# A hybrid encoder block on one core: router rows turned from h, and the p projection moved into the router's gap

## The chip, the cores and the metric

The kernel runs on one core of one Trainium2 chip. Its engines are PE (matrix products), DVE (vector), ACT (activation), POOL, and SP, which here only issues transfers; ACT and POOL issue some too. Transfers run on 16 DMA engines. The metric is the device time of one execution in microseconds.

## The reference

One layer over 512 tokens of 1024 channels: a mixer (pooling and a state-space scan, then `w_out`), a mixture of experts, and a gate on a projection of a second input `p`.

```python
h = h + jnp.concatenate([a, s], axis=-1) @ w_out[i]
h = h + hierarchical_moe(rmsnorm(h, g_ffn[i]), router_grp_w[i], router_grp_b[i], ...)
gate = jax.nn.sigmoid(rmsnorm(h, g_ple[i]) @ ple_gate_w[i] + ple_gate_b[i])
h = h + gate * (p[i] @ ple_proj_w[i])
return rmsnorm(h, g_final)
```

In `hierarchical_moe` every token takes the best of 4 groups by 4 logits and the two best of that group's 8 experts by 8 logits, all computed from the normalised row. An expert has three matrices of 1024 x 256 (gate, up, down), 1 MB each in f32; 32 experts are 96 MB. `p` is 512 x 256, its projection 256 x 1024.

## The kernel before, in words

Each engine runs a list of instructions written out by hand, with semaphores between them. Tokens lie in four tiles of 128 rows; a tile's 1024 columns are two halves of 512, so `h` has eight halves n = 0 to 7.

**Mixer's end and router.** PE adds the second part of `w_out` to each half (`wout(n, n, range(4, 8))`, 8 instructions in the trace, since an f32 matmul is run in two passes). DVE's `residual` adds it to `h`. ACT squares and sums the tile and takes the root; DVE's `norm` inverts it and writes the normalised rows to `zbuf`, columns permuted. POOL stores `h` to `h_d` and these rows to `v_d`. PE's `turned` turns a tile of `zbuf` (8 transposes), DVE scales it by the gain `g_ffn` into `ut`, PE's `logits` multiplies by the 36 router columns `rw` and adds the bias with one more matmul. A chain of small DVE instructions then picks experts; PE's `rank` (a triangular matmul) and `table` (8 matmuls of a one-hot) turn the picks into lists of rows.

**Experts.** Each expert takes up to 64 rows. POOL's `gather(q)` fetches the rows of experts 2q and 2q+1 from `v_d` by an indirect transfer into `moe`; PE's `x_rows` turns them, DVE's `x_out` scales them, `gu_step(e)` computes gate and up, ACT's `silu(e)` and DVE's `hidden` combine them, `h_step` turns the result, `down_step` multiplies by the third matrix, and POOL scatters the rows to `pairs_d`.

**Weights.** SP issues 96 loads of 1 MB, called pieces 0 to 95: piece 3e is gate of expert e, 3e+1 its up, 3e+2 its down. `place(p)` puts piece p into buffer p modulo 22; the buffers are parts of `ring`, `big`, `zbuf`, `h` and `ut` and come free one by one as the mixer and the router finish:

```python
sp.wait_ge(cat_done, NB)      # then pieces 6 to 11
sp.wait_ge(wo1_ps, 2 * NT)    # then 12 to 15
sp.wait_ge(v_stored, 16 * NT) # then 16, 17
sp.wait_ge(h_stored, 16 * NT) # then 18, 19
sp.wait_ge(slot_done, 1)      # then 20, 21
sp.wait_ge(gu_ps if k < 2 else dn_ps, e + 1)
```

The last line stands before each further piece, with e and k taken from p - 22.

**Tail.** After the experts PE turns `p` (8 transposes), ACT copies it out, PE makes eight projection halves (`proj(n)`, 4 instructions in the trace each), ACT copies each to `zbuf`. POOL's `moe_done` tells that all scatters have landed; SP then loads the pairs of tiles 0 to 3, with the second half of the gate's weights behind the first. DVE's `combine(t)` adds a tile's pairs to `h`, PE's `turned_h` turns it, DVE scales it, PE's `gate(n)` multiplies by the gate's weights (16 instructions in the trace a half), and bias, sigmoid, product with the projection, norm and store follow.

Of the kernel before, what the change touches and what calls it, by code (L numbers as in the profile page):

```python
# [26 lines left out]
ALU = mybir.AluOpType  # L27
# [106 lines left out]
def build(nc, A, out):  # L134
    ctx = ExitStack()
    with ctx:
# [20 lines left out]
        vec = sb("vec", 24 + 20)  # L157
# [16 lines left out]
        V_MIX, V_FFN, V_PLE, V_POOL, V_D, V_GLU = 0, 8, 36, 24, 28, 32  # L174
# [50 lines left out]
        h_d = scratch("h_d", [T, DM])  # L225
        tbl_d = scratch("tbl_d", [T * NE, 1], I32)
# [10 lines left out]
        h_stored, h_back = sem("h_stored"), sem("h_back")  # L237
# [57 lines left out]
        PP_BANK = (0, 2, 6, 7)  # L295
# [11 lines left out]
        E_PPW, E_PIN, E_PPT = 10 * PIECE, 11 * PIECE, 11 * PIECE + NT * DPLE  # L307
# [37 lines left out]
        def _(sp):  # L345
# [15 lines left out]
            for n, name in enumerate(("pool_scale", "ssm_d", "glu_b")):  # L361
# [3 lines left out]
            sp.dma_start(at(vrow, (12, 20), 0, [[1, P]]), dr(A["g_ple"], 0, [[P, KC], [1, P]])).then_inc(ld_vec, 16)  # L365
            sp.dma_start(at(big, ALL, KC * DP, [[DP, KC], [1, DP]]),
# [6 lines left out]
                         dr(A["router_grp_w"], 0, [[KC * NG, P], [NG, KC], [1, NG]])).then_inc(ld_poolw, 16)  # L373
            for g in range(NG):
                sp.dma_start(at(rw, ALL, NG + g * NEG, [[NG + NE, KC], [1, NEG]]),
                             dr(A["router_exp_w"], g * DM * NEG, [[KC * NEG, P], [NEG, KC], [1, NEG]])
                             ).then_inc(ld_poolw, 16)
            sp.dma_start(at(rbias, (0, 1), 0, [[1, NG]]), dr(A["router_grp_b"], 0, [[NG, 1], [1, NG]])
                         ).then_inc(ld_poolw, 16)
            sp.dma_start(at(rbias, (0, 1), NG, [[1, NE]]), dr(A["router_exp_b"], 0, [[NE, 1], [1, NE]])  # L380
# [37 lines left out]
            for p in range(4, 6):  # L418
                weights(sp, p)
            sp.wait_ge(cat_done, NB)  # L420
# [6 lines left out]
            sp.wait_ge(turned_ps, 1 + NT)  # L427
            for p in range(16, 18):
                weights(sp, p)
            sp.wait_ge(h_stored, 16 * NT)  # L430
# [20 lines left out]
            with sp.Else():  # L451
# [3 lines left out]
            sp.dma_start(at(ring, ALL, E_PIN, [[DPLE, NT], [1, DPLE]]),  # L455
                         dr(A["p"], 0, [[DPLE, P], [P * DPLE, NT], [1, DPLE]])).then_inc(ld_ppw, 16)
            sp.dma_start(at(ring, ALL, E_PPW, [[DM, 2], [1, DM]]),
                         dr(A["ple_proj_w"], 0, [[DM, P], [P * DM, 2], [1, DM]])).then_inc(ld_ppw, 16)

# [31 lines left out]
        def _(act):  # L491
# [67 lines left out]
            act.activation(at(vec, ALL, V_POOL, [[1, 20]]), bank[6][:, 0:20], ACT.Copy).then_inc(vec_done, 1)  # L559
# [105 lines left out]
            for t in range(NT):  # L665
# [4 lines left out]
                               bias=at(small, ALL, S_EPS, [[1, 1]]), scale=1.0 / DM).then_inc(rms_root, 1)  # L670

# [3 lines left out]
                           ).then_inc(ex_done, 1)  # L675
            act.wait_ge(df_done, 1)
# [3 lines left out]
            warm(6, ACT.Silu)  # L680

# [30 lines left out]
            act.wait_ge(ppt_ps, 1)  # L712
            for j in range(2):
                copy(at(ring, ALL, E_PPT + j * T, [[1, T]]), bank[1 + 2 * j][:, :], ppt_sb)
            for n in range(2 * NT):
                act.wait_ge(pp_ps, n + 1)
                copy(at(zbuf, ALL, n * 512, [[1, 512]]), bank[PP_BANK[n % 4]][:, :], pp_done)
# [46 lines left out]
        def _(dve):  # L764
# [207 lines left out]
            def residual(t):  # L972
                for n in (2 * t, 2 * t + 1):
                    dve.wait_ge(wo1_ps, n + 1)
                    hv = at(h, ALL, n * 512, [[1, 512]])
                    tt(hv, bank[n][:, :], hv, ALU.add).then_inc(h_done, 1)
# [828 lines left out]
```

## Time and profile before

| | us |
|---|---|
| median of 3 runs | 551.66 (548.49 to 551.7) |
| the profiled execution | 548.74 |
| its span | 546.8 |

| engine | busy us | share of the span |
|---|---|---|
| PE | 478.1 | 87% |
| DVE | 235.0 | 43% |
| POOL | 161.1 | 29% |
| ACT | 151.5 | 28% |

The span is what the profiler recorded from first to last instruction. The 16 DMA engines moved 147.04 MB at a mean of 269 GB/s, and the mean granted clock of PE was 0.948 of full speed. The shares are means over stages that have different limits, so each stage has to be read by itself.

### The profile page before, as it was taken

The page shows a single profiled execution, that of the slowest core. Times are in us where ns is not written, and L with a number is a line of the kernel's source. Part 1 is how long each engine was busy: PE and PEld are TensorE (multiplying, and loading weights), DVE is VectorE, ACT ScalarE, POOL GpSimd, SP SyncE. Part 2 cuts the span into 40 slices and gives each one's busy share as a digit, 9 for nine tenths or more (in the row PEclk, how much of TensorE's full clock was granted, in tenths as well). Part 3 has the DMA queues.
Part 4 walks back from the last instruction along what each step waited for, and adds up shares of the span by engine and source line. Part 5 has one row for each costly group of instructions (what it writes and reads, how often), then busy time and mean ns, then how long its engine had stood idle before and what let it go on. Part 6 is the DMA issues. An engine that isn't in the chain of part 4 may idle for free.

```text
span 546.8 us, 7009 instructions
## 1 busy us (share of the span) xinstructions
PE 478.1 (87%) x2649; PEld 273.5 (50%) x2649; DVE 235.0 (43%) x647; ACT 151.5 (28%) x249; POOL 161.1 (29%) x143
## 2 busy tenths in 40 slices
PE   3799999969999995389999999978696878989994
PEld 3355776524754465355555555544354454444441
DVE  4899988998032366322222222211221111253534
ACT  6334344445342231001111111101111102332464
POOL 1069999923220120102222222302212112001350
PEclk9899999979999998569999999989989989999997
DMA  8864200697275988858999999999999999680011
GB/s 306 161 152 90 48 0 2 191 119 189 75 299 223 400 311 342 340 224 336 421 417 420 418 416 420 420 420 417 422 419 418 421 398 363 245 341 1 0 77 77
DMA packets 57006, 147.04 MB, mean 269 GB/s; under 512 B 27480, under 2 KB 32620, under 8 KB 44172
## 3 DMA queue, kind: packets, MB, share of 16 engines
q1 hardware_dynamic: 50524, 133.89, 66.2%
q0 software_dynamic: 6048, 12.66, 6.1%
q8 instruction: 21, 0.34, 0.3%
q14 instruction: 13, 0.11, 0.1%
q10 hardware_dynamic: 400, 0.04, 0.1%
HBM read 138.67 MB, written 16.29 MB: 283 GB/s over the span
## 4 chain that ended last, share of the span: by engine, by line
PE 80%; DMA 6%; DVE 5%; issue 5%; ACT 2%; POOL 1%; SPq 0%; DVEq 0%; POOLq 0%
PE bank L1412 73%; DMA moe<-v_d,gidx_all 4%; PE bank L1669 3%; PE bank L1487 1%; PE bank L1683 1%; DMA h<-in_x_dram 1%; DVE ut L768 1%; DVE ring L768 1%; PE bank L1615 1%; DVE moe L768 1%; PE bank L1767 1%; DVE moe L784 1%; DVE ut L812 0%; POOL zbuf L1315 0%; DVE ut L1019 0%
## 5 line engine op out<-in xcount | busy, mean ns | idle before, releaser
L1412 PE MATMUL bank<-ring,moe 128*64 128x256 f32 (+3 forms) x1000 | 134.2, 400 | 12.8 <-issue 9.3
L1412 PEld LDWEIGHTS bank<-ring,moe 128*64 128x64 f32 (+1 forms) x1000 | 81.8, 149 | 49.2 <-issue 25.9
L1345 POOL DMA_INDIRECT pairs_d<-moe,sidx_all x32 | 31.9, 997 | 179.3 <-ACT moe L494 113.7
L768 DVE TENSOR_TENSOR vrow<-moe,bank 64x128 f32<-64x128 f32 x64 | 18.6, 291 | 138.0 <-ACT moe L685 137.0
L1412 PE MATMUL bank<-ut,big 128*128 128x512 f32 x128 | 59.1, 611 | 3.8 <-ACT ut L506 3.8
L1412 PE MATMUL bank<-big,ut 128*128 128x512 f32 x128 | 58.8, 619 | 0.9 <-ACT ut L624 0.9
L685 ACT ACTIVATE moe<-bank 64x256 f32<-64x256 f32 x32 | 12.1, 377 | 169.4 <-PE bank L1412 169.4
L1412 PE MATMUL bank<-ring,ut 128*128 128x512 f32 x128 | 55.7, 593 | 1.0 <-DVE ut L768 1.0
L494 ACT ACTIVATE moe<-bank 128x512 f32<-128x512 f32 x56 | 32.6, 598 | 70.7 <-PE bank L1412 60.4
L1412 PEld LDWEIGHTS bank<-big,ut 128*128 128x128 f32 x128 | 25.2, 199 | 32.8 <-issue 32.5
L768 DVE TENSOR_TENSOR ring<-ring,bank 128x64 f32<-128x64 f32 (+1 forms) x142 | 39.5, 278 | 2.8
L1412 PE MATMUL bank<-big,moe 128*64 128x256 f32 (+1 forms) x216 | 36.2, 430 | 4.6 <-issue 2.6
L1412 PEld LDWEIGHTS bank<-ut,big 128*128 128x128 f32 x128 | 24.0, 195 | 30.2 <-issue 26.2
L1412 PEld LDWEIGHTS bank<-ring,ut 128*128 128x128 f32 x128 | 24.0, 190 | 29.9 <-issue 29.9
L768 DVE TENSOR_TENSOR bank<-bank,ring 128x64 f32<-128x64 f32 (+1 forms) x142 | 35.2, 287 | 3.2 <-PE bank L1487 0.4
L1412 PE MATMUL bank<-zbuf,moe 128*64 128x256 f32 (+2 forms) x112 | 27.7, 498 | 7.1 <-issue 3.6
L1412 PE MATMUL bank<-ring 128*64 128x128 f32 (+1 forms) x128 | 31.7, 435 | 1.2 <-ACT ring L494 1.2
L1412 PEld LDWEIGHTS bank<-big,moe 128*64 128x64 f32 x216 | 20.0, 140 | 14.3 <-issue 5.8
L768 DVE TENSOR_TENSOR moe<-bank,vec 128x512 f32<-128x512 f32 x32 | 20.6, 687 | 14.4 <-PE bank L1669 14.4
L1340 POOL DMA_INDIRECT moe<-v_d,gidx_all x16 | 16.6, 1040 | 30.2 <-DVE sidx_all L1089 21.4
L1412 PEld LDWEIGHTS bank<-ring 128*64 128x64 f32 (+1 forms) x128 | 15.5, 163 | 16.6 <-issue 14.9
L1669 PE MATMUL bank<-cst,moe 128*128 128x128 f32 x128 | 17.7, 283 | 6.6 <-DMA moe<-v_d,gidx_all 6.6
(171 smaller groups left out, 551.5 us busy)
## 6 DMA issues: line engine op xcount, KB each, us to landing
ring<-in_exp_w_up_dram SPq DMA_DIRECT2D x19, 1024.0 KB
ring<-in_exp_w_down_dram SPq DMA_DIRECT2D x19, 1024.0 KB, 14.5
ring<-in_exp_w_gate_dram SPq DMA_DIRECT2D x18, 1024.0 KB
big<-in_exp_w_gate_dram SPq DMA_DIRECT2D x6, 1024.0 KB
big<-in_exp_w_up_dram SPq DMA_DIRECT2D x5, 1024.0 KB
big<-in_exp_w_down_dram SPq DMA_DIRECT2D x5, 1024.0 KB, 30.2
big<-in_w_in_dram SPq DMA_DIRECT2D x2, 2048.0 KB, 11.4
big<-in_w_out_dram SPq DMA_DIRECT2D x2, 2048.0 KB, 11.8
```

What stands on the lines that cost most here:

```text
L494: act.activation(o, i, ACT.Copy).then_inc(signal, 1)
L685: act.activation(at(moe, (0, CAP), M_SG, [[1, DE]]), at(bank[1 + e % 2], (0, CAP), 0, [[1, DE]]), ACT.Silu).then_inc(sg_sb, 1)
L768: return dve.tensor_tensor(o, a, b, op)
L784: return dve.tensor_scalar(at(dst, ALL, base + t * DM, [[1, P], [P, KC]]), at(h, ALL, t * DM, [[KC, P], [1, KC]]), at(small, ALL, col + t, ...
L1340: pool.indirect_dma_start(at(moe, ALL, M_XG + k * DM, [[1, DM]]), None, v_d, bass.IndirectOffsetOnAxis(ap=index, axis=0), bounds_check=T - ...
L1345: pool.indirect_dma_start(pairs, bass.IndirectOffsetOnAxis(ap=index, axis=0), at(moe, ALL, M_Y + k * 512, [[1, 512]]), None, bounds_check= ...
L1412: return pe.matmul(o, a, b, start=start, stop=stop, skip_group_check=loose)
L1487: last = pe.transpose(bank[B_WT + ri][:, (g % 4) * P:(g % 4 + 1) * P], rv(R_W + ri * 1024 + g * P, P), ident)
L1615: last = pe.transpose(bank[2 * t + j // 4][:, (j % 4) * P:(j % 4 + 1) * P], at(src, ALL, base + t * DM + j * P, [[1, P]]), ident)
L1669: last = pe.transpose(bank[j // 4 * 6][:, (j % 4) * P:(j % 4 + 1) * P], at(moe, ALL, M_XG + k * DM + j * P, [[1, P]]), ident)
L1683: return pe.transpose(bank[3][:, 0:P], vrow[:, :], ident)
L1767: last = pe.transpose(bank[2 * t + n][:, (j % 4) * P:(j % 4 + 1) * P], at(h, ALL, t * DM + j * P, [[1, P]]), ident)
```

## The change

Three parts.

1. `turned` takes tiles of `h` itself. The logits are multiplied by the inverse root of the row after the matmul, in the same DVE instruction that adds the bias (`rbias` now holds the bias on all partitions). The router's weights are loaded in the natural order of columns, and a second copy of `g_ffn` in that order (`V_FB`) scales the turned tile. The normalised rows are still stored to `v_d` for the gathers, but ACT writes them. `w_out` groups, turns and logits are interleaved in another order.
2. `p` and `ple_proj_w` are loaded into `moe` before the `cat_done` wait. `p` is turned after the last `w_out` group, and the eight projections stand around `rank` and `table`. ACT copies each half to one of two buffers in `moe` and stores it to a new tensor `pp_d` in memory. The first gate and up waits for the eighth copy, ACT's first silu for all stores. After the experts, SP loads `pp_d` back into `zbuf` behind the pairs of tile 1.
3. Turned rows of the experts are handed over in halves: PE signals after 4 transposes, DVE scales that half, and `gate_up` of the even expert waits for each half where it uses it.

```diff
@@ loads (SP)
             sp.wait_ge(yt_ps, NB)
             for p in range(4, 6):
                 weights(sp, p)
+            sp.dma_start(at(moe, ALL, M_PIN, [[DPLE, NT], [1, DPLE]]),
+                         dr(A["p"], 0, [[DPLE, P], [P * DPLE, NT], [1, DPLE]])).then_inc(ld_ppw, 16)
+            sp.dma_start(at(moe, ALL, M_PPW, [[DM, 2], [1, DM]]),
+                         dr(A["ple_proj_w"], 0, [[DM, P], [P * DM, 2], [1, DM]])).then_inc(ld_ppw, 16)
             sp.wait_ge(cat_done, NB)
...
                 if t == 0:
                     load_gate(1, ld_wple1)
+                if t == 1:
+                    sp.dma_start(at(zbuf, ALL, 0, [[DM, NT], [1, DM]]),
+                                 dr(pp_d, 0, [[DM, P], [P * DM, NT], [1, DM]])).then_inc(ld_pp, 16)
@@ ACT
+                if t == NT - 1:
+                    act.wait_ge(ppt_ps, 1)
+                    for j in range(2):
+                        copy(at(moe, ALL, M_PPT + j * T, [[1, T]]), bank[1 + 2 * j][:, :], ppt_sb)
+                act.wait_ge(rstd_done, NT + t + 1)
+                act.activation(at(zbuf, ALL, t * DM, [[1, P], [P, KC]]), at(h, ALL, t * DM, [[KC, P], [1, KC]]),
+                               ACT.Copy, scale=at(small, ALL, S_RS2 + t, [[1, 1]])).then_inc(v_done, 1)
+
+            def pp_out(n):
+
+                act.wait_ge(pp_ps, n + 1)
+                least(act, pp_stored[n % 2], 16 * (n // 2))
+                here = at(moe, ALL, M_PO + n % 2 * 512, [[1, 512]])
+                copy(here, bank[PP_BANK[n % 4]][:, :], pp_done)
+                act.wait_ge(pp_done, n + 1)
+                act.dma_start(dr(pp_d, n // 2 * P * DM + n % 2 * 512, [[DM, P], [1, 512]]), here
+                              ).then_inc(pp_stored[n % 2], 16)
...
             warm(6, ACT.Silu)
+            for n in range(2, 2 * NT):
+                pp_out(n)
+            for k in range(2):
+                act.wait_ge(pp_stored[k], 16 * NT)
@@ DVE
-                dve.tensor_copy(tt_l, bank[2 * t][:, 0:36]).then_inc(logit_sb, 1)
+                dve.scalar_tensor_tensor(at(logit, ALL, t * 36, [[1, 36]]), bank[2 * t][:, 0:36],
+                                         at(small, ALL, S_RS2 + t, [[1, 1]]), rbias[:, :], ALU.mult, ALU.add
+                                         ).then_inc(logit_sb, 1)
@@ POOL
-            pool.wait_ge(idx_done, 3)
+            pool.wait_ge(idx_done, 2)
...
             gather(0)
             gather(1)
+            pool.wait_ge(idx_done, 3)
@@ PE
+            pe.wait_ge(ppt_sb, 2)
+            for n in range(3):
+                proj(n)
+            pe.wait_ge(logit_sb, NT)
+            proj(3)
             rank()
+            proj(4)
             table()
+            for n in range(5, 2 * NT):
+                proj(n)
...
             x_step(0)
+            pe.wait_ge(pp_done, 2 * NT)
             gu_step(0)
```

PE from the end of `w_out` to the first expert. `big,ut` are `w_out` groups (4 a half), `cst,zbuf` and `cst,h` tile turns, `rw,ut` logits, `moe 128x512` projections (2 a half), `ut,cst` rank, `ut 128x32` table, `cst,moe` the turn of `p` and of gathered rows. Before:

```order
L1615 MATMUL bank<-cst,zbuf 128x128 x8
L1412 MATMUL bank<-big,ut 128x512 x8
L1615 MATMUL bank<-cst,zbuf 128x128 x8
L1412 MATMUL bank<-rw,ut 128x36 x8
L1412 MATMUL bank<-rbias,cst 128x36
...
L1412 MATMUL bank<-ut,cst 128x160
L1412 MATMUL bank<-ut 128x32 x8
L1669 MATMUL bank<-cst,moe 128x128 x8
```

and now:

```order
L1441 MATMUL bank<-rw,ut 128x36 x8
L1441 MATMUL bank<-big,ut 128x512 x4
L1673 MATMUL bank<-cst,moe 128x128 x8
L1644 MATMUL bank<-cst,h 128x128 x8
L1441 MATMUL bank<-rw,ut 128x36 x16
L1441 MATMUL bank<-moe 128x512 x8
L1441 MATMUL bank<-ut,cst 128x128
L1441 MATMUL bank<-ut,cst 128x160
L1441 MATMUL bank<-moe 128x512 x2
L1441 MATMUL bank<-ut 128x32 x8
L1441 MATMUL bank<-moe 128x512 x6
L1718 MATMUL bank<-cst,moe 128x128 x8
```

The last `w_out` group now stands behind three turns and two logit groups (before it, one turn), and the projections fill the place where PE went straight from logits to rank and from table to the gathered rows.

ACT from the norms of the router to the first expert: `small<-small` is a root, `zbuf<-h,small` the normalised rows, `moe<-bank 128x512` a copy out of PSUM, `ut<-ut` an exponential, `moe<-bank 64x256` silu. Before:

```order
L498 ACTIVATE zbuf,small<-h 128x1024
L669 ACTIVATE small<-small 128x1
L502 ACT_TABLE_LOAD
L502 ACTIVATE small<-small 128x1
L674 ACTIVATE ut<-ut 128x16
L677 ACTIVATE ut<-ut 128x4
```

and now:

```order
L499 ACTIVATE moe<-bank 128x512 x2
L681 ACTIVATE zbuf<-h,small 128x128x8
L507 ACT_TABLE_LOAD
...
L499 ACTIVATE moe<-bank 128x512
L691 DMA pp_d<-moe 128x512
L701 ACTIVATE ut<-ut 128x4
...
L499 ACTIVATE moe<-bank 128x512
L691 DMA pp_d<-moe 128x512
L713 ACTIVATE moe<-bank 64x256 x2
```

Eight pairs of a copy and a store now stand between the last row of the router's norms and the first silu.

## Rows read from the trace of the kernel before

**Rows 1.** The page's DMA row: busy tenths in 40 equal slices of 13.67 us

```profile
DMA  8864200697275988858999999999999999680011
```

**Rows 2.** Windows: busy us by engine, clock, DMA share, GB/s; the expert stage

```profile
core 0: us, PE busy (x) PEld busy (x) DVE busy (x) ACT busy (x) POOL busy (x), PEclk, DMA share, GB/s
255.00:440.00 185.00, 165.51 (x1198) 96.52 (x1198) 41.03 (x107) 25.71 (x53) 40.51 (x40) 0.97 1.02 419
```

**Rows 3.** The chain that ended last, 195 to 245 us: start, us, what

```profile
200.75 0.88 PE bank L1615 x8
...
207.77 4.30 PE bank L1412 x36
...
218.50 1.31 PE bank L1412 x4
...
222.09 3.63 PE bank L1412 x16
...
227.62 4.14 DMA moe<-v_d,gidx_all
...
235.16 6.36 PE bank L1412 x32
```

**Rows 4.** Timeline, issues by SP and POOL: start, us, engine, line, what

```profile
200.78 0.33 SPq L336 DMA_DIRECT2D big<-in_exp_w_gate_dram  x1
...
205.68 0.53 POOL L1331 DMA_DIRECT2D v_d<-zbuf  x1 [3.37 <-DVE zbuf L784]
...
215.98 0.33 SPq L336 DMA_DIRECT2D zbuf<-in_exp_w_up_dram  x1
...
241.54 0.33 SPq L336 DMA_DIRECT2D ring<-in_exp_w_up_dram  x1
```

**Rows 5.** Time to landing: last v_d store; 256 KB stores of out; min/median/max of 16 gathers

```profile
DMA to landing us min/median/max: 10.3/10.3/10.3
...
out_dram<-ring SPq DMA_DIRECT2D x2, 256.0 KB, 2.0
...
DMA to landing us min/median/max: 3.5/8.9/9.8
```

**Rows 6.** Windows around the start of the expert stage, columns as in rows 2

```profile
170.00:174.00 4.00, 4.00 (x11) 1.74 (x10) 1.66 (x2) 1.53 (x2) 0.00 (x0) 1.00 0.00 0
213.00:235.00 22.00, 6.89 (x28) 5.99 (x28) 11.52 (x50) 1.69 (x3) 2.55 (x3) 0.51 0.84 331
235.00:240.00 5.00, 4.84 (x24) 2.75 (x26) 0.11 (x1) 0.00 (x0) 0.54 (x1) 0.50 0.39 149
240.00:245.00 5.00, 3.88 (x33) 2.51 (x31) 2.01 (x5) 0.38 (x1) 0.00 (x0) 0.94 0.49 159
235.00:255.00 20.00, 18.71 (x125) 10.41 (x126) 3.72 (x11) 1.96 (x5) 1.57 (x2) 0.86 0.60 227
```

**Rows 7.** The chain inside the expert stage, one wait and what followed it

```profile
359.10 3.65 issue
362.74 7.08 PE bank L1412 x40
```

**Rows 8.** The tail: chain of waits, timeline, and a window with columns of rows 2

```profile
464.09 14.01 PE bank L1412 x32
...
470.11 0.09 POOL L1401 MEMSET fill<- 1x1 int32 x1 [5.82 <-issue]
...
474.87 2.99 DVE L1177 SCALAR_TENSOR_TENSOR h<-big,small,h 128x512 f32<-128x512 f32 x4 [14.97 <-DMA big<-pairs_d]
478.78 1.09 PE L1767 MATMUL bank<-cst,h 128*128 128x128 f32 x8 [0.69 <-ACT zbuf L494]
...
480.91 7.11 PE bank L1412 x16
...
479.00:539.00 60.00, 58.67 (x160) 27.35 (x158) 27.25 (x41) 25.73 (x42) 15.97 (x12) 1.00 0.23 92
```

**Rows 9.** ACT: the page's group of copies, and the first silu on the timeline

```profile
L494 ACT ACTIVATE moe<-bank 128x512 f32<-128x512 f32 x56 | 32.6, 598 | 70.7 <-PE bank L1412 60.4
...
241.55 0.38 ACT L685 ACTIVATE moe<-bank 64x256 f32<-64x256 f32 x1 [23.07 <-PE bank L1412]
```

More of the change, by code:

```diff
@@ L236, in build @@
         down_ready = [sem(f"down_ready{k}") for k in range(LOADS)]
-        h_stored, h_back = sem("h_stored"), sem("h_back")
+        h_stored, h_back, ld_pp = sem("h_stored"), sem("h_back"), sem("ld_pp")
+        pp_stored = [sem(f"pp_stored{k}") for k in range(2)]
         dve_step, pool_step = sem("dve_step"), sem("pool_step")
@@ L675, in _ @@
                            ).then_inc(ex_done, 1)
+            for n in range(2):
+                pp_out(n)
             act.wait_ge(df_done, 1)
@@ L710, in _ @@
                 pass
[L712 to L717, printed above, removed]
             warm(1)
@@ L990, in logits @@
                 dve.wait_ge(log_ps, t + 1)
[L991 to L992 removed]
+                dve.scalar_tensor_tensor(at(logit, ALL, t * 36, [[1, 36]]), bank[2 * t][:, 0:36],
+                                         at(small, ALL, S_RS2 + t, [[1, 1]]), rbias[:, :], ALU.mult, ALU.add
+                                         ).then_inc(logit_sb, 1)
             dve.wait_ge(wo0_done, 2 * NT)
[L995 to L996 removed]
+            dve.wait_ge(ld_poolw, 16 * 8)
+            for n in range(4):
+                residual(n)
             norm(0)
[L998 removed]
+            turned(0, 2, V_FB, ut_done)
+            residual(4)
+            residual(5)
             norm(1)
+            turned(1, 3, V_FB, ut_done)
+            logits(0)
+            residual(6)
             norm(2)
[L1001 to L1004 removed]
+            turned(2, 4, V_FB, ut_done)
+            logits(1)
+            residual(7)
+            turned(3, 5, V_FB, ut_done)
+            logits(2)
             norm(3)
[L1006 to L1008 removed]
             logits(3)
@@ L1622, in logits, with wout1 @@
                 for j in range(KC):
-                    mm(dst, at(ut, ALL, j * T + t * P, [[1, P]]), at(rw, ALL, j * 36, [[1, 36]]), j == 0, False)
-                mm(dst, at(cst, (0, 1), C_ONE, [[1, P]]), at(rbias, (0, 1), 0, [[1, 36]]), False, True
-                   ).then_inc(log_ps, 1)
-            for t in range(NT):
-                if t == NT - 1:
-                    turned(zbuf, 0, v_done, 0)
-                for n in (2 * t, 2 * t + 1):
-                    wout(n, n, range(4, 8)).then_inc(wo1_ps, 1)
-            for t in range(1, NT):
-                turned(zbuf, 0, v_done, t)
-                logits(t - 1)
-            logits(NT - 1)
+                    last = mm(dst, at(ut, ALL, j * T + t * P, [[1, P]]), at(rw, ALL, j * 36, [[1, 36]]), j == 0, j == KC - 1)
+                last.then_inc(log_ps, 1)
+            def wout1(n):
+                wout(n, n, range(4, 8)).then_inc(wo1_ps, 1)
+            for n in range(4):
+                wout1(n)
+            turned(h, 0, h_done, 0)
+            wout1(4)
+            wout1(5)
+            turned(h, 0, h_done, 1)
+            logits(0)
+            wout1(6)
+            turned(h, 0, h_done, 2)
+            logits(1)
+            wout1(7)
+            pe.wait_ge(ld_ppw, 32)
+            for k in range(NT):
+                for j in range(2):
+                    last = pe.transpose(bank[1 + 2 * j][:, k * P:(k + 1) * P],
+                                        at(moe, ALL, M_PIN + k * DPLE + j * P, [[1, P]]), ident)
+            last.then_inc(ppt_ps, 1)
+            turned(h, 0, h_done, 3)
+            logits(2)
+            logits(3)
             def rank():
@@ L1670, in x_rows, with gate_up @@
                                         at(moe, ALL, M_XG + k * DM + j * P, [[1, P]]), ident)
-                return last
-            def gate_up(k, odd, gate_w, up_w, dst):
+                    if j % 4 == 3:
+                        last.then_inc(xT_ps, 1)
+            def gate_up(k, odd, gate_w, up_w, dst, rows=0):
                 for j in range(KC):
+                    if rows and j % 4 == 0:
+                        pe.wait_ge(xT_sb, rows - 1 + j // 4)
                     for n, w in enumerate((gate_w, up_w)):
```

88 lines of the change are left out of this document (33 added, 55 removed).

## The prediction

> **What bounds the kernel now.** I read the page's 40 slices first, then windows, the chain of waits, and the timeline at the two seams of the expert stage. In the slices the DMA row stands at 9 from about 255 us to 450 us [rows 1]. The window from 255 to 440 confirms it: all 16 DMA engines busy at 419 GB/s, while PE still has 19.5 us idle [rows 2]. The expert stage loads 96 pieces of 1 MB (three per expert). 22 are loaded ahead; the other 74 can only be asked for as experts give their buffers back, the first of them at 241.54 us, when gate and up of expert 0 are done [rows 4]. So three stretches count. Up to 241.5 us a chain of latencies: logits, router, gather, first expert. From there to about 462 us bytes: the end of the stage is its start plus bytes over 419 GB/s, plus whatever time the DMA engines stood idle. From 480.9 us to the end PE: 58.67 of 60 us busy from 479 to 539 [rows 8].
>
> The second thing to see is where DMA is idle near that start: it moves 0 GB/s from 170 to 174, and only 227 GB/s on the mean of 235 to 255 [rows 6]. Against 419 GB/s these 20 us lack 20 x (419 - 227) / 419 = 9.2 us of transfer time. That is the slack before the stage is bound by bytes.
>
> The profiled execution took 548.74 us, its span 546.8, so 1.9 us lie outside. I sum shifts against it and put the sum on the median of the runs, 551.66, which is 2.9 us above this execution.
>
> **Part 1: rows turned from h, root on the logits.** PE no longer waits for a normalised row. Two tile turns (0.88 each [rows 3]) and two logit groups now stand ahead of the last `w_out` matmuls. A pair of logit groups with its bias took 4.30 for 36 instructions [rows 3]; without the bias 32 of them, so 1.9 a group. The last `w_out` group therefore ends 2 x 0.88 + 2 x 1.9 = 5.6 us later, at 206.3 instead of 200.7. The last logits don't: bias matmuls saved 4 x 0.24 = 1.0, turning `p` costs 8 transposes = 0.9, all PE work otherwise the same and dense. Logits ready: -0.3 to 0 us.
>
> What is queued behind that moved wait is SP: pieces 12 to 15 go out when the eight `w_out` groups are done, 200.78 now [rows 4], 206.4 then. Row 3's normalised copy moves from DVE to ACT, behind two copies of turned `p`; its store to `v_d` goes from 205.68 to about 212. It took 10.3 us to land [rows 5], so `v_stored` (pieces 16 and 17 wait for it) comes at 222, where pieces 16 and 17 now go out at 215.98 [rows 4]. Gathers also wait for it, but not before 225, so it costs the gather nothing. It does cost DMA idle time: about 5.6 us more without pieces queued, partly filled by the `v_d` stores that also move later.
>
> **Part 2: projection in the router's gap.** The loads of `p` and its weights (1.5 MB, 3.8 us) go out before the wait for `cat_done`, into the stretch at 0 GB/s [rows 6]: nothing. The eight projections are 14.01 us for 32 instructions [rows 8], 1.75 each. Three fit between logits and the router's first matmul (212 to 217), the fourth ends near 218.6, just as that matmul's mask comes (218.50 [rows 3]): 0.2 us late at worst. The gain is the clock: now PE has nothing from 212 on, and the granted clock is 0.51 from 213 to 235 and 0.50 to 240 [rows 6], the lower of its two levels (1.2 and 2.4 GHz), so rank took 1.31 and the table 3.63 us [rows 3]. Kept busy, it should stay at 1.00 and these halve: -0.6 and -1.8. With one index write fewer to wait for (0.3) the first gather goes out at 225.0 instead of 227.6.
>
> It then meets a DMA queue that isn't idle: now the engines had just drained and it landed in 4.14 us [rows 3]; the 16 gathers range from 3.5 to 9.8 with a median of 8.9 [rows 5]. With pieces 16 to 19 issued at 222, I take 9: landing at 234, 2.2 us later than 231.8. Halving the turn gives back 1.0 to 1.3 us. PE runs dry at 228.5, so its clock falls again, as it does after the wait of 3.65 us at 359 [rows 7], and gate/up of expert 0 again takes about 6.3 us.
>
> **The new wait** is the price I can't read. Each of eight projection halves leaves through ACT into one of two 256 KB buffers, and its third use waits for the first store to land, and so on. PE's first gate/up waits for the eighth copy (0.6 us each [rows 9]), and ACT's first silu for all stores. The nearest rows: a 256 KB store to memory, with nothing else moving, landed in 2.0 us, the 512 KB store of `v_d` under load in 10.3 [rows 5]. Loads and gathers under load land about 5 us later than alone (3.5 against 8.9), so I take 2 + 5 = 7 under load. Store 0 goes out at 214.3 and lands at 221.3; there the queue has a hole (SP waits for `v_stored`), so the second round takes 3 to 5; the third is loaded. Copies 2, 4, 6 then fall at 221.9, 225.6 and 233.4, copy 7 near 236.5, and its store lands at 243.5. Against 235.16 [rows 3] gate/up starts 1.4 late, and silu, 241.55 before [rows 9], comes at 243.5. **Start of the stage: +2.** Ends: with 10.3 a round it would be +13 or more, with 2.0 a round the copies no longer decide.
>
> The Trainium skill's page "DMA: Bandwidth & Descriptors", section "Anatomy of one DMA — SWDGE (gpsimd) path", gives a transfer 2.0 us plus its bytes over 436 GB/s (fitted on POOL's path), 2.6 us for a half. By it the copies end with the projections at 229 and the new wait costs nothing. The row of 10.3 us for twice the bytes doesn't fit it under load, so I keep it as a rival only.
>
> **Bytes.** From 206 us on DMA must move pieces 12 to 21, the `h` and `v` stores, three gathers and now 2 MB of projection. Without the change it is through by 237. With it, DMA begins 5.6 us later, has 2.1 MB / 419 = 5 us more, and fewer holes (about 1 us instead of 2): about 246. Later by 9.5, of which the 9.2 us of slack absorb nearly all: the end of the stage can't come earlier than now by much even if PE starts at once. Floor +0.5; with the start at +2 I get **+2** at the end of the stage.
>
> **Part 3: the tail.** The projections stood on the path: 464.09 to 478.1, a last copy, then the turn of tile 0 at 478.78, gates from 480.91 [rows 8]. But `moe_done` comes at 470.11 and the first combine only at 474.87, when its pairs have landed; it ends at 477.86 [rows 8]. So of 14 us only those above the next wait go: turn and scaling after 477.86 take 1.7, gates start near 479.6, -1.3. Against it, PE is now idle for 16 us before, and starts at half clock. At the last such start the clock was 0.50 in 235 to 240 and 0.94 in 240 to 245 [rows 6], gate/up beginning at 235.16: some 5 us at half speed, so +2.6. For it: 1.5 MB less is queued behind the last weights, so the last scatter, which needed 5.8 us until 470.11, may land 1 to 3 us sooner: -1.7. The 2 MB of projection come back between the pairs of tile 1 and tile 2. Those of tiles 2 and 3 come 5 us later for it, but PE turns tile 2 only after three gates of 16 x 0.43 us, near 502: nothing. **Tail: -0.4** (-3 to +2).
>
> **Sum:** +2 - 0.4 = +1.6 on the likeliest values, 553.3. The price of the stores leans upward (each us of latency counts three times), so I say **554**.
>
> **Rivals.**
> (a) Forecast: stores 5 to 7.5 us under load, +0.5 to +5: 552 to 557, chance 0.48.
> (b) Slower: the two buffers decide. At 8.5 us a round under load copy 7 comes at 241.5 and the last store at 249, +7.5 at the start of the stage, nothing there to absorb it: 559, at 10 us 563. It decides from about 7.7 us. For it: 10.3 [rows 5]; against: half the bytes. Chance 0.30.
> (c) Stores quick, the stage bound by bytes at once: +0.5, tail -0.4 to -3: 549 to 551.5. Chance 0.12.
> (d) Faster: DMA catches up (fewer holes than I count, or more of the slack usable), the first gather lands in 4 us, PE never goes cold, and the stage starts 6 us earlier: 545. Against it: the byte count. Chance 0.10.
>
> A measurement of this kernel tells 1% (5.5 us) from no change. Slower by more: (b) and the edge of (a), 0.32. Faster by more: 0.10. Between: 0.58. Range: 547.5 to 562, leaving out most of (d) and the end of (b).
>
> **What would show it.** Right: piece 12 issued near 206, the clock 1.00 at rank and table, the first gather issued near 225, ACT waiting for stores between projection copies, `w_gate` of expert 0 starting between 235 and 239, DMA full from 206 to 246, gates of the tail beginning at half clock. Wrong: stores of 3 us or of 10, or an expert stage that ends earlier than it began late, which would mean that bytes don't set its end.

## The result, and the profile after

| | before | changed |
|---|---|---|
| median (range, runs), us | 551.68 (548.49 to 552.47, 4) | 557.15 (556.79 to 557.54, 4) |
| profiled execution, us | 548.74 | 556.93 |
| its span, us | 546.8 | 555.2 |

The ratio is 1.0122, 95% interval 1.0092 to 1.0151: slower by 5 to 8 us. It lies in the forecast range (547.5 to 562), 3 us above the forecast of 554.0 and just outside rival (a)'s 552 to 557.

First the windows of the changed kernel (columns as in [rows 2]), to be read beside [rows 2] and [rows 6]:

```profile
255.00:440.00 185.00, 167.37 (x1209) 91.63 (x1207) 40.34 (x107) 26.34 (x54) 40.58 (x40) 0.97 1.00 413
...
170.00:174.00 4.00, 4.00 (x11) 1.81 (x10) 1.66 (x2) 1.72 (x2) 0.00 (x0) 1.00 0.85 321
213.00:235.00 22.00, 18.02 (x50) 8.41 (x48) 9.79 (x45) 5.22 (x11) 2.10 (x2) 0.88 1.01 402
...
245.00:248.00 3.00, 3.00 (x18) 1.68 (x16) 0.00 (x0) 0.00 (x0) 0.00 (x0) 0.50 0.00 0
```

The hole at 170 is filled (321 GB/s for 0), and from 213 to 235 DMA is full and PE busy 18.0 us of 22 (6.9 before). But a new hole follows: from 245 to 248 nothing moves, and PE is at half clock. ACT's timeline says why (copies L499, stores L691 with their issue time, in brackets what ended the idle time before):

```profile
215.10 0.36 ACTq L691 DMA_DIRECT2D pp_d<-moe  x1
...
222.85 0.60 ACT L499 ACTIVATE moe<-bank 128x512 f32<-128x512 f32 x1 [3.60 <-DMA pp_d<-moe]
223.48 0.33 ACTq L691 DMA_DIRECT2D pp_d<-moe  x1
223.91 0.60 ACT L499 ACTIVATE moe<-bank 128x512 f32<-128x512 f32 x1 [0.46 <-ACT moe L499]
224.53 0.33 ACTq L691 DMA_DIRECT2D pp_d<-moe  x1
231.78 0.60 ACT L499 ACTIVATE moe<-bank 128x512 f32<-128x512 f32 x1 [7.27 <-DMA pp_d<-moe]
...
235.53 0.60 ACT L499 ACTIVATE moe<-bank 128x512 f32<-128x512 f32 x1 [3.15 <-DMA pp_d<-moe]
...
239.99 0.60 ACT L499 ACTIVATE moe<-bank 128x512 f32<-128x512 f32 x1 [3.87 <-DMA pp_d<-moe]
240.62 0.33 ACTq L691 DMA_DIRECT2D pp_d<-moe  x1
242.57 0.60 ACT L499 ACTIVATE moe<-bank 128x512 f32<-128x512 f32 x1 [1.99 <-DMA pp_d<-moe]
243.20 0.33 ACTq L691 DMA_DIRECT2D pp_d<-moe  x1
249.90 0.38 ACT L713 ACTIVATE moe<-bank 64x256 f32<-64x256 f32 x1 [6.73 <-PE bank L1441]
```

From a store's issue to the copy that reuses its buffer: 7.75 us (215.10 to 222.85), 8.3 (223.48 to 231.78), 11.0 (224.53 to 235.53), and 7.6 for the one issued at 232.40. From issue to landing the eight stores took 7.7, 6.3, 8.2, 10.9, 7.5, 6.3, 3.1 and 2.0 us; the last was issued at 243.20, when the DMA engines had run dry (0.67 busy from 242 to 243, 0.03 from 243 to 244), and ACT's wait for it cost nothing here. The eighth copy comes at 242.57, and PE's timeline shows who waits for it:

```profile
211.09 8.81 PE L1441 MATMUL bank<-moe 128*128 128x512 f32 x16
219.74 0.66 PE L1441 MATMUL bank<-ut,cst 128*128 128x128 f32 x4
...
222.69 1.97 PE L1441 MATMUL bank<-ut 128*128 128x32 f32 x16 [0.58 <-DVE ut L790]
224.50 7.09 PE L1441 MATMUL bank<-moe 128*128 128x512 f32 x12
235.34 1.93 PE L1718 MATMUL bank<-cst,moe 128*128 128x128 f32 x8 [3.75 <-DMA moe<-v_d,gidx_all]
243.22 6.54 PE L1441 MATMUL bank<-ring,moe 128*64 128x256 f32 x32 [5.96 <-ACT moe L499]
```

The rows of expert 0 are there at 235.34, yet gate and up start at 243.22 instead of 235.16 [rows 3], after 5.96 us of idle time that ends with the copy. So piece 22 is asked for at 249.81, not 241.54 [rows 4]:

```profile
205.92 0.33 SPq L338 DMA_DIRECT2D big<-in_exp_w_gate_dram  x1
...
220.71 0.33 SPq L338 DMA_DIRECT2D zbuf<-in_exp_w_up_dram  x1
...
249.81 0.33 SPq L338 DMA_DIRECT2D ring<-in_exp_w_up_dram  x1
```

These 8.3 us are then carried unchanged to the end. Key times of every profile, in us ("gather" is the first gather's issue, "rows" the first turn of its rows, "stage" the time from the first silu to the last gate and up, "tail" from there to the end of the span):

| kernel | gather, rows | first gate/up | first silu | last gate/up | stage | tail |
|---|---|---|---|---|---|---|
| before | 227.62, 231.81 | 235.16 | 241.55 | 453.92 | 212.4 | 92.9 |
| changed | 226.30, 235.34 | 243.22 | 249.90 | 462.39 | 212.5 | 92.8 |
| projection left in tail | 227.76, 236.35 | 238.34 | 242.79 | 455.41 | 212.6 | 92.9 |
| projection alone moved | 226.60, 231.61 | 241.63 | 247.55 | 459.80 | 212.3 | 92.5 |
| first gate/up not held | 226.63, 235.73 | 237.72 | 251.46 | 465.56 | 214.1 | 93.2 |
| two stores | 224.97, 233.34 | 234.87 | 239.92 | 452.28 | 212.4 | 93.8 |
| weights held back | 225.11, 230.24 | 232.66 | 236.47 | 459.71 | 223.2 | 93.3 |
| warm tail | 226.03, 235.22 | 245.88 | 251.04 | 463.36 | 212.3 | 90.5 |
| `w_out` first | 226.25, 231.71 | 233.70 | 238.56 | 451.13 | 212.6 | 94.6 |
| `w_out` first, once more | 225.90, 232.40 | 234.39 | 239.11 | 451.40 | 212.3 | 94.6 |
| eight buffers | 227.80, 238.12 | 240.10 | 245.45 | 458.69 | 213.2 | 93.5 |
| eight buffers, `w_out` first | 226.88, 236.46 | 238.45 | 242.65 | 456.18 | 213.5 | 92.9 |
| the same, warm tail | 226.43, 236.31 | 238.30 | 243.99 | 456.96 | 213.0 | 90.3 |

Last the tail of the changed kernel, beside [rows 8] (chain of PE, POOL and DVE on the timeline):

```profile
462.39 5.39 PE L1441 MATMUL bank<-ring,moe 128*64 128x256 f32 x40 [2.36 <-DMA ring<-in_exp_w_up_dram]
...
468.42 1.94 PE L1441 MATMUL bank<-ring,moe 128*64 128x512 f32 x8 [0.38 <-DVE moe L1149]
483.95 1.09 PE L1810 MATMUL bank<-cst,h 128*128 128x128 f32 x4 [13.59 <-DVE h L1203]
...
487.30 9.15 PE L1441 MATMUL bank<-ring,ut 128*128 128x512 f32 x16 [0.87 <-DVE ut L790]
...
477.38 0.09 POOL L1429 MEMSET fill<- 1x1 int32 x1 [4.62 <-issue]
...
482.27 2.99 DVE L1203 SCALAR_TENSOR_TENSOR h<-big,small,h 128x512 f32<-128x512 f32 x4 [13.90 <-DMA big<-pairs_d]
```

Where 14 us of projections stood, PE now idles 13.6 us, and the first gate takes 9.15 us for 7.11. From the last down (ending at 461.9 and 470.4) to the end of the span it is 84.9 and 84.8 us.

### The profile page after: what moved, and what is told of

Same layout as the page of the kernel before. It is cut to its first block and busy times, and to the rows that moved or that the text cites. A ratio compares the mean times of both kernels' runs of the same rounds, so it can differ in the third digit from the quotient of the medians.

```text
span 555.2 us, 7015 instructions
## 1 busy us (share of the span) xinstructions
PE 480.8 (87%) x2641; PEld 267.2 (48%) x2641; DVE 230.8 (42%) x643; ACT 159.4 (29%) x253; POOL 160.3 (29%) x143
## 5 line engine op out<-in xcount | busy, mean ns | idle before, releaser
L1441 PEld LDWEIGHTS bank<-ring,moe 128*64 128x64 f32 (+1 forms) x1000 | 79.2, 149 | 54.9 <-issue 16.6
L499 ACT ACTIVATE moe<-bank 128x512 f32<-128x512 f32 x66 | 38.5, 597 | 91.8 <-PE bank L1441 60.9
L1441 PE MATMUL bank<-ring,ut 128*128 128x512 f32 x128 | 57.7, 610 | 0.9 <-DVE ut L790 0.9
L1441 PE MATMUL bank<-zbuf,moe 128*64 128x256 f32 (+2 forms) x112 | 26.0, 480 | 7.1 <-DMA zbuf<-in_exp_w_up_dram 3.7
L1441 PEld LDWEIGHTS bank<-big,moe 128*64 128x64 f32 x216 | 18.8, 143 | 16.4 <-DMA big<-in_exp_w_up_dram 5.3
L1441 PE MATMUL bank<-ut,moe 128*64 128x256 f32 (+1 forms) x104 | 21.7, 450 | 2.2 <-DMA ring<-in_exp_w_up_dram 2.2
L1149 DVE COPY moe<-bank 128x128 f32<-128x128 f32 x32 | 9.3, 292 | 29.7 <-PE bank L1735 29.7
L1435 POOL TENSOR_TENSOR ring<-ring,zbuf 128x512 f32<-128x512 f32 x6 | 8.1, 1351 | 46.7 <-ACT ring L751 46.7
```

Of the source, the lines that this page charges most:

```text
L499: act.activation(o, i, ACT.Copy).then_inc(signal, 1)
L1149: dve.tensor_copy(at(moe, ALL, M_HT + (e % 2) * P, [[1, P]]), bank[3][:, 0:P]).then_inc(hT_sb, 1)
L1435: seq(pool.tensor_tensor(sg, sg, at(zbuf, ALL, n * 512, [[1, 512]]), ALU.mult))
L1441: return pe.matmul(o, a, b, start=start, stop=stop, skip_group_check=loose)
```

## The experiments

Two theories to begin with. A: the start of the expert stage sets its end one for one, and the two store buffers make the start late. B: the bytes (5 us more of them) or the later pieces 12 to 17 set the end, and the stores only happen to be slow. Each kernel ran beside the kernel before on the same chip; ratios are against it.

**Projection left in the tail** (the change without part 2).

```diff
-            pe.wait_ge(ppt_sb, 2)
-            for n in range(3):
-                proj(n)
             pe.wait_ge(logit_sb, NT)
-            proj(3)
             rank()
-            proj(4)
             table()
...
-            pe.wait_ge(pp_done, 2 * NT)
             gu_step(0)
```

> The changed kernel with part 2 undone: p is loaded, turned and projected after the experts as before; no stores of the projection. Theory A (the rounds of stores through two buffers set the start of the expert stage): gate and up of expert 0 is done near 243 us instead of 249.8, later than the 241.5 of before only because pieces 12 to 15 leave at 206 and the first gather meets a full queue; 553 to 555. Theory B (the delay comes from part 1, the weights that leave 5 us later): the start stays near 248 and the time near 557. Theory C (part 1 gives a gain of its own): below 550.

551.51 us, ratio 1.0013 (0.9987 to 1.0039), less than the 553 to 555 expected; gate and up end at 242.79 as expected. Without part 2 the loss is gone. What is left nearly cancels: from the first turn of gathered rows to gate and up it takes 1.99 us instead of 3.35, a gain of 1.36 for part 3, and gate and up take 4.41 us for 6.33, but the rows come 8.6 us after the gather's issue instead of 4.2. The silu is 1.2 us later than before.

**Projection alone moved** (the kernel before with part 2).

```diff
+            for n in range(3):
+                proj(n)
+            proj(3)
             rank()
+            proj(4)
             table()
+            for n in range(5, 2 * NT):
+                proj(n)
...
+            pe.wait_ge(pp_done, 2 * NT)
             gu_step(0)
```

> The kernel before with part 2 alone: projection in the gap, stored and loaded back; rows still turned from the normalised copy, weights 12 to 15 still leave at 200.8. Theory A: the stores still go through two buffers, start of the expert stage at 244 to 249, time 554 to 557. Theory B: without the later weights the start returns to 242 and the time to 551 or less.

554.27 us, ratio 1.0069 (1.0043 to 1.0095). ACT's timeline, three of its copies and the first silu:

```profile
225.74 0.60 ACT L498 ACTIVATE moe<-bank 128x512 f32<-128x512 f32 x1 [5.96 <-DMA pp_d<-moe]
...
238.71 0.60 ACT L498 ACTIVATE moe<-bank 128x512 f32<-128x512 f32 x1 [7.03 <-DMA pp_d<-moe]
...
240.99 0.60 ACT L498 ACTIVATE moe<-bank 128x512 f32<-128x512 f32 x1 [1.68 <-DMA pp_d<-moe]
...
247.55 0.38 ACT L709 ACTIVATE moe<-bank 64x256 f32<-64x256 f32 x1 [5.97 <-PE bank L1432]
```

The wait is there without parts 1 and 3, with pieces 12 to 15 asked for at the old time (200.77). The silu is 6.0 us late and the last gate and up 5.9. Part 2 alone costs less than the whole change, though (1.0069 against 1.0122; 6.0 us at the silu against 8.35): part of the change's loss comes only from part 2 together with the other two. Which of their effects on the stores' rounds makes the difference wasn't taken apart.

**Two stores.** All eight projections are made and copied, but only the first two halves are stored, so no later copy waits for a transfer. The tail reloads 2 MB of `v_d` in place of `pp_d`; the product of the gate therefore takes other numbers.

```diff
-                least(act, pp_stored[n % 2], 16 * (n // 2))
+                if n >= 2:
+                    act.wait_ge(pp_stored[n % 2], 16)
+                    act.wait_ge(pp_done, n)
...
+                if n >= 2:
+                    return
                 act.dma_start(dr(pp_d, ...), here)
```

> The changed kernel, but only projection halves 0 and 1 are stored; the other six are copied out of PSUM and thrown away, and what comes back behind the experts is the tensor v_d of the same size (the gate's product is left out in effect). Theory A (the rounds of stores set the start, and the start sets the end): the eighth copy falls near 232 us, gate and up of expert 0 end near 242 or earlier, the experts end 7 to 8 us before those of the changed kernel: 549 to 551. Theory D (bytes set the end): only the 1.5 MB not stored count, 3.7 us: 553 to 554.

549.08 us, ratio 0.9968 (0.9941 to 0.9994), 8 us less than the changed kernel's median. PE and ACT on the timeline:

```profile
233.34 1.33 PE L1723 MATMUL bank<-cst,moe 128*128 128x128 f32 x8 [3.07 <-DMA moe<-v_d,gidx_all]
...
234.87 4.93 PE L1446 MATMUL bank<-ring,moe 128*64 128x256 f32 x32 [0.20 <-DVE moe L795]
...
239.92 0.38 ACT L718 ACTIVATE moe<-bank 64x256 f32<-64x256 f32 x1 [9.02 <-PE bank L1446]
```

Gate and up start 1.5 us after the rows, and the silu comes 1.63 us sooner than before; the last gate and up, at 452.28, is 1.64 sooner. So the last six stores are what made the change slow. This run doesn't part their waits from their 1.5 MB; the run with eight buffers goes some of the way.

**First gate and up not held.** PE waits only for the copy out of the bank that it needs; the other waits stay.

```diff
-            pe.wait_ge(pp_done, 2 * NT)
+            pe.wait_ge(pp_done, 5)
             gu_step(0)
+            pe.wait_ge(pp_done, 2 * NT)
```

> The changed kernel, but the first gate and up waits only for the copy out of its own PSUM bank (the fifth), and PE waits for all eight after it. Silu still waits for all stores. Theory A: gate and up of expert 0 run from about 238 to 244, silu waits for the last store near 249, so the weights of expert 7 leave 5 us earlier but the chain of experts only by 1: 555 to 557. Were the PE wait alone the cause (theory A1), 550 to 551.

560.15 us, ratio 1.0169 (1.013 to 1.0208): no gain, and some 3 us more than the expected 555 to 557. PE starts 5.5 us sooner (237.72), but then the silu is what waits, in the same queue as the copies:

```profile
243.47 0.60 ACT L499 ACTIVATE moe<-bank 128x512 f32<-128x512 f32 x1 [2.76 <-DMA pp_d<-moe]
244.10 0.33 ACTq L691 DMA_DIRECT2D pp_d<-moe  x1
251.46 0.38 ACT L713 ACTIVATE moe<-bank 64x256 f32<-64x256 f32 x1 [7.38 <-DMA pp_d<-moe]
```

Pieces 22 and 23, asked for at 242.12, now stand beside the last store, which took 7.36 us; in the changed kernel the same store, with nothing else asked for, landed in 2.0. Taking away PE's wait alone gains nothing, because it calls the weights that make ACT's wait late.

**Weights held back.** SP waits for all eight stores before pieces 16 to 21.

```diff
             sp.wait_ge(v_stored, 16 * NT)
+            for k in range(2):
+                sp.wait_ge(pp_stored[k], 16 * NT)
             for p in range(16, 18):
                 weights(sp, p)
```

> The changed kernel, but pieces 16 to 21 wait until all eight stores of the projection have landed, so the stores and the first gather meet no weights. Theory A: stores land in 2 to 3 us, the eighth copy comes with the end of the projections near 232, the gather lands in 4 us, PE stays warm, gate and up of expert 0 end near 237 to 240; if the end follows the start the kernel takes 546 to 549. Theory D: the DMA engines are idle for some 10 us more before 235, pieces 16 to 21 end near 248, and the experts end 1 to 3 us later than before the change however early they start: 552 to 554.

555.87 us, ratio 1.008 (1.0052 to 1.0109), above both theories' times, though the start came as theory A had it. This run measures what the weights do to the stores. The first two, beside pieces 12 to 15, take 8.4 and 7.8 us to land as in the changed kernel (7.7 and 6.3). The other six, with pieces 16 to 21 held back, take 2.0, 2.0, 4.1, 4.3, 2.0 and 2.2, where they took 8.2, 10.9, 7.5, 6.3, 3.1 and 2.0. ACT's timeline, the second round:

```profile
223.63 0.33 ACTq L693 DMA_DIRECT2D pp_d<-moe  x1
...
225.75 0.60 ACT L501 ACTIVATE moe<-bank 128x512 f32<-128x512 f32 x1 [1.10 <-DMA pp_d<-moe]
```

The gather's rows are there after 5.1 us, not 9.0, and the first silu comes at 236.47, 5.1 us sooner than in the kernel before. It isn't worth it, because now bytes are short. Windows of this kernel, columns as in [rows 2]:

```profile
206.00:235.00 29.00, 27.04 (x131) 16.55 (x131) 14.79 (x59) 12.41 (x20) 4.14 (x5) 0.94 0.76 275
235.00:246.00 11.00, 9.80 (x80) 5.68 (x78) 3.04 (x8) 1.35 (x3) 0.47 (x1) 1.00 0.92 368
246.00:460.00 214.00, 184.11 (x1291) 99.90 (x1289) 43.37 (x115) 28.27 (x58) 43.04 (x43) 0.94 1.01 416
```

From the first silu to the last gate and up it takes 223.2 us, not 212.4. In that time the DMA engines move 92.9 MB at 416 GB/s; in the kernel before they move 86.9 MB at 409 GB/s. The 6.0 MB between them are about the six pieces held back, which now fall into the stage. DMA never goes idle behind 239 us: this is what a stage looks like whose end is set by its bytes.

**Warm tail.** 14 matmuls of 128x512 over constants (28 passes in the trace), into a free bank that nobody reads, between the last down and the wait for `moe_done`.

```diff
+            for n in range(7):
+                for j in range(2):
+                    mm(bank[6][:, :], ident, at(cst, ALL, 0, [[1, 512]]), j == 0, j == 1)
             pe.wait_ge(moe_done, 1)
```

> The changed kernel with 14 more matmuls of 128x512 on constants between the last expert and the tail, into a bank that is free then: work that nothing needs, as long as PE would wait. If the half clock at the tail's first gate costs what the sum said, gates run at 0.43 us a matmul from the first one, and the kernel takes 2 to 2.6 us less than the changed one, 554.5 to 555. If PE isn't the tail's bound, no difference.

555.35 us, ratio 1.0079 (1.0055 to 1.0104), 1.8 us under the changed kernel's median; the intervals of the two ratios overlap, so the times alone don't settle it. In its profile the stage begins 1.1 us later than in the changed kernel's, but the tail is 90.5 us for 92.8, and the first gate has its old price (PE's timeline):

```profile
472.95 12.29 PE L1441 MATMUL bank<-cst 128*128 128x512 f32 x28
...
487.94 7.11 PE L1441 MATMUL bank<-ring,ut 128*128 128x512 f32 x16 [0.88 <-DVE ut L790]
```

**`w_out` first** (the projection left in the tail, and all `w_out` groups ahead of the second turn and the logits).

```diff
             turned(h, 0, h_done, 0)
-            wout1(4)
-            wout1(5)
+            for n in range(4, 8):
+                wout1(n)
             turned(h, 0, h_done, 1)
             logits(0)
-            wout1(6)
             turned(h, 0, h_done, 2)
             logits(1)
-            wout1(7)
```

> As the kernel with part 2 undone, but all w_out groups stand before the second turn and the logits, so that pieces 12 to 15 leave at 200 as before the change. Theory B2 (interleaving logits ahead of w_out costs the first gather its empty queue): the first gather goes out near 226.5, lands in 4 us, gate and up of expert 0 end near 239, 2 us earlier than before the change, and the kernel takes 549 to 550 against 551.2. If the order doesn't matter: 551.5, as with part 2 undone.

549.64 us, ratio 0.9957 (0.9925 to 0.9989). Pieces 12 to 15 go out at 201.27 instead of 207.01, the first gather's rows are there 5.5 us after its issue instead of 8.6, and the silu comes at 238.56, 4.2 us sooner than with the changed order. In the profiles only the order makes this difference; in the times it is 1.9 us (551.51 to 549.64), and the intervals of the two ratios just touch. Part of it is lost in the tail, which is 1.7 us longer, because the first gate is slow here too, with the projections right ahead of it:

```profile
478.12 8.80 PE L1423 MATMUL bank<-ring,ut 128*128 128x512 f32 x16 [1.03 <-DVE ut L774]
```

PE was busy 13.7 of the 14 us from 461 to 475, and the granted clock was 1.00 there and 0.60 and 0.55 from 478 to 482. In the kernel before, with the same instructions ahead of it, the first gate took 7.11 us. So an idle PE in front isn't the only thing that a slow first gate follows. Once more in the last comparison:

> The version with w_out first and the projection left in the tail once more, beside the others on one chip: ratio 0.993 to 0.999 as before. It is the fastest if moving the projection is worth nothing even without its waits; it is beaten by 2 us by the last one if the warm tail pays for itself.

549.3 us, ratio 0.9972 (0.9948 to 0.9996); the first gate took 8.80 us again.

**Eight buffers.** All eight halves are kept in `zbuf` (its normalised rows are stored by then), no copy waits for a store, ACT's first silu doesn't either, and pieces 16 and 17 are loaded last of the 22, when the stores have landed. The first copy waits until the normalised rows are stored, so all copies come later than 221.8.

```diff
-            for p in range(16, 18):
-                weights(sp, p)
...
+            for k in range(2):
+                sp.wait_ge(pp_stored[k], 16 * NT)
+            for p in range(16, 18):
+                weights(sp, p)
...
-                least(act, pp_stored[n % 2], 16 * (n // 2))
-                here = at(moe, ALL, M_PO + n % 2 * 512, [[1, 512]])
+                if n == 0:
+                    act.wait_ge(v_stored, 16 * NT)
+                here = at(zbuf, ALL, n * 512, [[1, 512]])
```

> The changed kernel with all eight projected halves kept until stored (in the memory of row tiles that are stored by then), so that no copy waits for a store; pieces 16 and 17 are loaded last of the 22, when the eight stores have landed. If the two buffers are what made the change slow and the byte count is the floor behind them: first gate/up at 235 to 238, first silu at 240 to 243, about 8 us sooner than in the changed kernel; the last down ends not 220.4 us after the silu but at about 465.5, since the version with two stores ended at 461.9 by bytes and this one stores 1.5 MB more (3.6 us at 419 GB/s); time about 552, ratio 1.00 to 1.005. If only the start counted: 549 (last down at 461 to 462). If the stores cost in some other way than by their buffers (contention with gather and weights): 556 or more, with the first gate/up early and the stage still at 470.

552.43 us, ratio 1.0024 (0.9998 to 1.0049). The time is as expected, the way to it isn't: ACT no longer waits, but the gather does.

```profile
227.80 1.10 POOL L1366 DMA_INDIRECT moe<-v_d,gidx_all  x1 [13.79 <-DVE sidx_all L1113]
...
231.43 0.60 ACT L501 ACTIVATE zbuf<-bank 128x512 f32<-128x512 f32 x1 [1.12 <-PE bank L1440]
...
238.12 1.97 PE L1717 MATMUL bank<-cst,moe 128*128 128x128 f32 x8 [6.72 <-DMA moe<-v_d,gidx_all]
...
245.45 0.38 ACT L712 ACTIVATE moe<-bank 64x256 f32<-64x256 f32 x1 [13.42 <-PE bank L1440]
```

The copies are through at 232.0, 11 us sooner. The first rows come 10.3 us after the gather's issue: it shares the DMA engines with 2 MB of stores and four pieces. So the silu is 4.4 us sooner than in the changed kernel (expected 7 to 10), and still 3.9 later than before. And my reason for 465.5 was wrong: I had taken the end of the run with two stores for a limit by bytes, but its stage took 212.4 us from the first silu, as long as all the others.

**Both, and with a warm tail.** Eight buffers with all `w_out` groups first; then the same with the 28 passes.

```diff
             turned(h, 0, h_done, 0)
-            wout1(4)
-            wout1(5)
+            for n in range(4, 8):
+                wout1(n)
...
+            for n in range(7):
+                for j in range(2):
+                    mm(bank[6][:, :], ident, at(cst, ALL, 0, [[1, 512]]), j == 0, j == 1)
             pe.wait_ge(moe_done, 1)
```

> As the kernel with eight buffers, and all w_out groups ahead of the second turn and the logits, so that pieces 12 to 15 go out about 4 us sooner. By bytes the stage ends 2 to 4 us sooner than with eight buffers alone, at 462 to 463.5; time 548 to 550, as the version with w_out first and the projection left in the tail (549.6). If only the start counted, nothing changes against eight buffers alone (within 1 us) unless the ranking moves.

> As the last, with 28 dummy passes of 128x512 into a free bank between the last down and the wait for the pairs, so that PE stays busy: the first gate of the tail takes 7.1 us instead of some 9.2, time 2 us less, 546 to 548. If it is the stage, not the clock, that moved the time of the earlier run with such matmuls: same as the last within 0.5 us. The dummy products are read by nobody.

550.72 us, ratio 0.9992 (0.9967 to 1.0016), and 547.35 us, ratio 0.9931 (0.9908 to 0.9953). Beside them `w_out` first with the projection in the tail has 549.3: moving the projection shows no gain by itself, even with no copy waiting for a store, and what it can win in the tail shows only with work that keeps PE busy behind the experts. The first of the two ended a little above its 548 to 550, and 1.7 us under eight buffers alone; the second is as expected. The last has the lowest median of the study and is faster than both kernels of the case (0.7% less than the kernel before). Against `w_out` first with the projection in the tail it isn't settled: 547.35 to 549.3 in the medians, but the intervals overlap (0.9908 to 0.9953, 0.9948 to 0.9996). PE's timeline of its tail:

```profile
466.54 12.28 PE L1440 MATMUL bank<-cst 128*128 128x512 f32 x28
...
481.44 7.10 PE L1440 MATMUL bank<-ring,ut 128*128 128x512 f32 x16 [0.88 <-DVE ut L789]
```

The 28 passes save 3.4 us in the medians; in the profiles the tail is 2.6 us shorter, and 2.0 of them are the first gate's.

## Why the prediction was right and wrong

**What bounds the kernel: right, with one clause untested.** "The end of the stage is its start plus bytes over 419 GB/s" holds; the time from start to end is nearly the same everywhere: in eight of the thirteen profiles the last gate and up follows the first silu by 212.3 to 212.6 us, in the three with pieces 16 and 17 late by 213.0 to 213.5; only the run with the first gate and up not held (214.1) and that with weights held back (223.2) stand apart. That bytes are what fills it is shown by the run with weights held back, with 6.0 MB more in a stage 10.9 us longer. The floor of +0.5 ("the 9.2 us of slack absorb nearly all") stays untested: no run with the changed kernel's bytes began early enough to meet it but the one with weights held back, which had emptied the queue first. The run with two stores began 1.6 us sooner than the kernel before and stayed 1.6 sooner, and `w_out` first 3.0 and 2.8, but these have 1.5 and 2 MB less to move, so by the prediction's own sum they had slack left. The sum had DMA busy until 246; it ran dry near 243.

**Part 1: right.** Piece 12 at 205.92 (said 206.4), `v_stored` at 220.7 (222). The prediction said of the later `v_stored` that "it costs the gather nothing", but took 9 us for the gather's landing with pieces 16 to 19 issued at 222; it took 9.0. Not foreseen is that the order makes this price: with `w_out` first the rows came 5.5 and 6.5 us after its issue in two profiles, with the changed order and no projection after 8.6.

**The router's gap: the clock right at rank and table, wrong between them, and half of the gain.** Rank took 0.66 and table 1.97 us for 1.31 and 3.63 [rows 3], as said. But the gather went out at 226.30, not 225.0, because rank started 1.2 us later than before instead of 0.2: PE was still in projection 3. The projections took 0.55 us an instruction instead of 0.44 there, since the clock fell while PE was busy (below). DVE had the mask ready at about 218.3.

**The stores: the step that failed.** The prediction's rounds were 7, 3 to 5 and 7 us, "there the queue has a hole (SP waits for `v_stored`)". They measured 7.75, 8.3 to 11.0 and 7.6. The first and the last were well sized; the second was taken from a hole that the prediction's own `v_stored` at 222 had closed: pieces 16 to 19 went out from 220.7 on, ahead of the second pair at 223.5. Copies 2, 4 and 6 fell at 222.85, 231.78 and 239.99 (said 221.9, 225.6, 233.4), the eighth at 242.57 (236.5). Gate and up was 8.1 late, silu 8.35, where +2 was said and rival (b) had +7.5 with its threshold at 7.7 us a round. The mechanism was named, only its size was off. With pieces 16 to 21 held back the second round took 2.0 us a store, so it is the weights that make it 8.2 and 10.9. The last store was taken at 7 us and landed in 2.0; ACT's wait for it, the prediction's reason for a silu at 243.5, didn't count. The Trainium skill, "DMA: Bandwidth & Descriptors", section "Anatomy of one DMA — SWDGE (gpsimd) path", by its fit gives an estimate of 2.6 us for such a half. The halves with no weights beside them (2.0 to 2.2 us) are near it, those beside weights (6.3 to 10.9 in the changed kernel) aren't.

**The tail: right.** Said -0.4, measured -0.1 in the span. From the last down to `moe_done` 7.0 us for 8.2 (-1.2, said -1.7), from there to the combine 4.9 for 4.8, from the combine to the gates 5.0 for 6.0 (-1.0, said -1.3), first gate 9.15 for 7.11 (+2.0, said +2.6).

**The sum.** +8.5 at the stage and -0.1 in the tail are the 8.4 us between the two spans. The profiled execution of before is one of its fastest, so the medians differ by 5.5. The prediction added its shifts to the median, 551.66; with the shift that was measured this gives 560.1, 6 us above its 554. That the time came out only 3 us above it is luck.

**What stays open.** That weights in the queue make the gather slow is shown once (5.1 us with them held back, 9.0 without); why it still takes 5 to 6 us in one order with pieces 16 to 19 out before it, and 10 with eight buffers, was argued from what stands in the queues with it. Nor is it shown how much of the gain with two stores is waiting and how much bytes: eight buffers, which take away the waits and keep the bytes, give 4.4 of its 10 us at the first silu, but move pieces 16 and 17 too.

## What to carry to other kernels

A load stream that drains before its consumer starts, as here, turns each microsecond of a late first consumer into a microsecond at the end; so before filling a gap there with work, count what that work puts between the gap and the first consumer, on every engine's queue. With two buffers drained by stores, the third copy and every later one wait for a landing under load: eight halves made three rounds of it, 27.5 us from the first store to the last copy. The landing time has to be read at the moment at which each round runs, with all loads that are issued just before it. When work is moved away from behind a wait, the engine can come out of that wait at half clock: look for the price there (2.0 us here) before counting the gain.

## What the runs showed of the hardware that was not expected

- The clock of PE fell to half while PE was busy throughout. In the changed kernel it was 1.00 from 208 to 211, and then (windows of 2 us):

```profile
211.00:213.00 2.00, 2.00 (x6) 1.04 (x6) 1.41 (x7) 1.98 (x2) 0.53 (x1) 0.63 0.93 340
213.00:215.00 2.00, 2.00 (x3) 0.67 (x2) 1.71 (x9) 1.06 (x4) 0.00 (x0) 0.52 1.01 422
215.00:217.00 2.00, 2.00 (x6) 0.95 (x5) 1.75 (x10) 0.57 (x2) 0.00 (x0) 1.00 1.03 426
...
225.00:227.00 2.00, 2.00 (x4) 0.87 (x3) 1.73 (x11) 0.00 (x0) 0.70 (x1) 0.55 1.02 393
```

  The first dip follows 36-column logits and the short transposes before them, the second the 32-column table. In the run with weights held back the first dip is missing (1.00 from 209 to 221), with the same instructions; with eight buffers and `w_out` first both are (1.00 from 206 to 229). What decides it stays open.
- A 256 KB store on ACT's queue landed after 6.3 to 10.9 us in the changed kernel beside 1 MB loads, and after 2.0 with none beside it, as with nothing moving [rows 5].
- `moe_done` follows the start of the last gate and up by 14.9 to 15.0 us in all nine profiles with `p` loaded early, whether that gate and up took 5.39 us or 7.08, and by 16.2 to 16.3 in the four with its loads in the tail. So the last expert's speed doesn't set it.
- ACT's copy of 128x1024 with permuted columns took 2.06 us, against 1.06 for the square over the same size.
